# A two-layer decoder trunk on eight cores: four buffers for the first rows, later clears and casts, the first out-projection weights kept in the MLP tile

## The diff under test

- The first item's rows c=2 and c=3 are normalised into a part of `aT` instead of the two `ub` buffers in turn; the waits of their squares for earlier transposes are gone with that.
- The clears of `S`, `Sb0`, `tails`, `dc` and the ones follow `pre(0)` on VectorE; only the identity's cast stays ahead of it.
- GpSimd waits for the second block of rows before its first DMA.
- The whole-tensor casts of `convw` and `dskip` move from the first steps to groups 5 and 6 of item 0. Item 0 takes both of them, group by group, straight from float32 through GpSimd's queue.
- Item 0's 8 out-projection units are loaded once, one for each group, into `aT`, and serve both halves of its out-projection. They no longer pass through ring A and are not written back then; their first use in the ring is now item 1.
- The string RUNS is new from its 27th character on.

```diff
--- before.py
+++ after.py
@@ -24,39 +24,39 @@
 
 
 RUNS = (
-    "PPPPPPPPXXXPXXXXXXXXXXXXXXXXXYXYXXYYXXYYYXYXYXXXXYPXXXXXYYXXYYXYXXYXYXYXXXYXXXYXYXXXXYXYYXXXYYYXXYYXXXYXYXXXXYXXXXYYYX"
...
+    "PPPPPPPPXXXPXXXXXXXXXXXXXXYXYXYXXXYXYYXYXXXXXXXXXYXYXXYXXYYXYXXXYXYXYYYXYYXXYXXXXXXYXXYYYXYXXXYXYYYXXXXXXXYYXXXXXXYXPY"
...
     "BBBBBBBBBBBBBBBBBBBBBBBBBBBBBBBBBBBBBBBBBBBBBBBBBBBBBBBBBBBBBB"
 )
 
@@ -329,7 +329,8 @@
         ev_set, dn_set, rsd_set = count("ev_set"), count("dn_set"), count("rsd_set")
         cs_out = count("cs_out")
         cs_in = [count("cs_in%d" % i) for i in range(2)]
-        di_in = count("di_in")
+        di_in, di_first = count("di_in"), count("di_first")
+        out_first = count("out_first")
         pe = count("pe")
         init_v, init_a, init_p = count("init_v"), count("init_a"), count("init_p")
         ssa_set, sq_sum = count("ssa_set"), count("sq_sum")
@@ -357,6 +358,16 @@
 
         hrow = [hbuf[2 + c // 2][:, c % 2 * 512:c % 2 * 512 + 512] for c in range(NCH)]
 
+        def out_unit(i):
+
+            return aT[:, 4 * i:4 * i + 4, :].rearrange("p a t -> p (a t)")
+
+        def u_buf(key, c):
+
+            if key == ("a", 0) and c >= 2:
+                return aT[:, 2 * c - 4:2 * c - 2, :].rearrange("p a t -> p (a t)")
+            return ub[c % 2]
+
         def per_head(col, c, n=4):
 
             return col.unsqueeze(3).broadcast_to([128, c, n, 64])
@@ -401,7 +412,7 @@
                 bk = ps.take(E, "A", ("ut", key, c), (ut_set, (key, c))).bitcast(BF16)
                 E.wait_ge(u_set, (key, c))
                 for f in range(8):
-                    m = e.transpose(bk[:, f * 128:(f + 1) * 128], ub[c % 2][:, f * 128:(f + 1) * 128], ident_b)
+                    m = e.transpose(bk[:, f * 128:(f + 1) * 128], u_buf(key, c)[:, f * 128:(f + 1) * 128], ident_b)
                 pe.inc(m, ("ut", key, c))
 
             def pre(k):
@@ -425,7 +436,11 @@
                     if item + 1 < NITEM:
                         E.wait_ge(ut_set, (("a", item + 1), 3))
                     for i in range(nu):
-                        wi, w3 = weights(lane, 2, u0 + i)
+                        if item:
+                            wi, w3 = weights(lane, 2, u0 + i)
+                        else:
+                            w3 = out_unit(i).rearrange("p (k j) -> p k j", k=2)
+                            E.wait_ge(out_first, i)
                         for kk in range(2):
                             for c in (2 * pr, 2 * pr + 1):
                                 for half in range(2):
@@ -444,7 +459,8 @@
                             pe.inc(m, ("o", lane, item, pr))
                         else:
                             pe.inc(m, ("ow", lane, item, pr, i))
-                        weights_done(lane, wi)
+                        if item:
+                            weights_done(lane, wi)
                         yield
 
                 def src_ready(lane, item, f):
@@ -505,7 +521,7 @@
                         weights_done("A", wi)
                     yield
                 bk = [ps.take(E, "A", ("cv", t, g, i), (xc_set, (t, g, i))) for i in range(4)]
-                E.wait_ge(*((cw_in, (t, g)) if g or t else (cw_first, 0)))
+                E.wait_ge(*((cw_in, (t, g)) if t else (cw_first, g)))
                 E.wait_ge(xr_dve, (t, g, "head"))
                 E.wait_ge(xr_act, (t, g, 2))
                 E.wait_ge(xr_dve, (t, g, 3))
@@ -574,7 +590,7 @@
                 def intra(p):
                     bk = ps.take(E, "A", ("ya", t, g, p), (yi_set, (t, g, p, "sum")))
                     E.wait_ge(xb_act, (t, g, p))
-                    E.wait_ge(di_in, (t, g))
+                    E.wait_ge(*((di_in, (t, g)) if t else (di_first, g)))
                     E.wait_ge(mt_set, (t, g, 3))
                     for cc in range(2):
                         c = 2 * p + cc
@@ -721,7 +737,7 @@
 
             def lane_p():
 
-                E.wait_ge(init_v, "zeros")
+                E.wait_ge(init_v, "ident")
                 yield from pre(0)
                 yield from dt_product(0)
                 yield from dt_turned(0)
@@ -784,11 +800,9 @@
 
             def pre_chunk(key, c, hb, arrived):
                 E.wait_ge(*arrived)
-                if c >= 2:
-                    E.wait_ge(pe, ("ut", key, c - 2))
-                elif key != ("a", 0):
-                    E.wait_ge(pe, ("ut", before(key), c + 2))
-                ssa_set.inc(e.activation(ub[c % 2], hb, AF.Square, scale=1.0 / 32.0, accum_out=ssa[:, c:c + 1]), (key, c))
+                if key != ("a", 0):
+                    E.wait_ge(pe, ("ut", key, c - 2) if c >= 2 else ("ut", before(key), c + 2))
+                ssa_set.inc(e.activation(u_buf(key, c), hb, AF.Square, scale=1.0 / 32.0, accum_out=ssa[:, c:c + 1]), (key, c))
 
             def pre(k):
                 key = ("a", k)
@@ -1056,7 +1070,7 @@
         def vector_lanes(e, E):
             def u_chunk(key, c, hb):
                 E.wait_ge(rsa_set, (key, c))
-                u_set.inc(e.tensor_scalar(ub[c % 2], hb, rsa[:, c:c + 1], None, ALU.mult), (key, c))
+                u_set.inc(e.tensor_scalar(u_buf(key, c), hb, rsa[:, c:c + 1], None, ALU.mult), (key, c))
 
             def ut_chunk(key, c, uT, norm):
                 E.wait_ge(pe, ("ut", key, c))
@@ -1412,15 +1426,15 @@
             def lane_p():
 
                 E.wait_ge(cst_in, 0)
-                m = e.tensor_copy(ident_b, cst[:, C_ID:C_ID + 128])
-                for tile, v in ((ones_f, 1.0), (ones_b, 1.0), (S, 0.0), (Sb0, 0.0), (tails, 0.0), (dc, 0.0)):
-                    m = e.memset(tile, v)
-                init_v.inc(m, "zeros")
+                init_v.inc(e.tensor_copy(ident_b, cst[:, C_ID:C_ID + 128]), "ident")
                 E.wait_ge(init_a, "nA")
                 init_v.inc(e.tensor_scalar(nA, nA, -1.0, None, ALU.mult), "nA")
                 E.wait_ge(init_v, "nA")
                 E.wait_ge(pcols_in, 0)
                 yield from pre(0)
+                for tile, v in ((ones_f, 1.0), (ones_b, 1.0), (S, 0.0), (Sb0, 0.0), (tails, 0.0)):
+                    m = e.memset(tile, v)
+                init_v.inc(m, "zeros")
                 yield from dt_product(0)
                 yield from dt_turned(0)
                 E.wait_ge(prep_in, 0)
@@ -1473,8 +1487,6 @@
                     if k == 0 and s == 1:
                         ind_in.inc(e.dma_start(out=rhsG, in_=ind_d[:, 0:1024]), "rhs", 16)
                         ind_in.inc(e.dma_start(out=lhsG, in_=ind_d[:, 1024:1280]), 0, 16)
-                        cw_cast.inc(e.dma_start(out=cwb_d.rearrange("g p f -> (g p) f"), in_=cw_d.rearrange("g p f -> (g p) f")), 0, 16)
-                        di_cast.inc(e.dma_start(out=db_d.rearrange("g p f -> (g p) f"), in_=di_d.rearrange("g p f -> (g p) f")), 0, 16)
                     if 1 <= s < 5:
                         pre_chunk(("a", k), s - 1)
                     yield
@@ -1537,7 +1549,23 @@
                 u = U_CAST + 8 * (t - 2) + g
                 if U_CAST <= u < NU:
                     cast_out.inc(e.dma_start(out=wb_d[u], in_=ws_d[u]), u, 16)
-                for _ in range(13):
+                if (t, g) == (0, 5):
+                    cw_cast.inc(e.dma_start(out=cwb_d.rearrange("g p f -> (g p) f"), in_=cw_d.rearrange("g p f -> (g p) f")), 0, 16)
+                if (t, g) == (0, 6):
+                    di_cast.inc(e.dma_start(out=db_d.rearrange("g p f -> (g p) f"), in_=di_d.rearrange("g p f -> (g p) f")), 0, 16)
+                for _ in range(5):
+                    yield
+                if t == 0:
+                    if g == 0:
+                        E.wait_ge(pe, ("ut", ("a", 0), 3))
+                    out_first.inc(e.dma_start(out=out_unit(g), in_=ws_d[U_OUT + g]), g, 16)
+                    if g:
+                        E.wait_ge(pe, ("ya", 0, g - 1, 1))
+                    di_first.inc(e.dma_start(out=DI.rearrange("p j q -> p (j q)"), in_=di_d[g]), g, 16)
+                    if g < 7:
+                        E.wait_ge(pe, ("cv", 0, g, 3))
+                        cw_first.inc(e.dma_start(out=cwd.rearrange("p a b -> p (a b)"), in_=cw_d[g + 1]), g + 1, 16)
+                for _ in range(8):
                     yield
 
             def ssd_b(t, g):
@@ -1580,8 +1608,9 @@
 
             def lane_p():
 
+                init_p.inc(e.memset(mhalf, -0.5), 0)
+                E.wait_ge(h_in[1], ("pre", 0, 1))
                 wdt_in.inc(e.dma_start(out=wdt.rearrange("p a b -> p (a b)"), in_=wdt_d[:, :]), 0, 16)
-                init_p.inc(e.memset(mhalf, -0.5), 0)
                 cw_first.inc(e.dma_start(out=cwd.rearrange("p a b -> p (a b)"), in_=cw_d[0]), 0, 16)
                 E.wait_ge(init_p, 0)
                 yield from pre(0)
@@ -1763,11 +1792,11 @@
                                      (t, g, "r", i) if i == 0 else (t, g), 16)
                 for _ in range(9 - late):
                     yield
-                if g or t:
+                if t:
```

(46 more changed lines are left out.)

## The computation

```python
def reference(x, ...):
    h = x
    for i in range(2):
        u = rms_norm(h, mix_pre_norm[i])
        mix = ssd_mixer(u, ...) if i == 0 else swa_sink_attention(u, ...)
        h = h + rms_norm(mix, mix_post_norm[i])
        f = jnp.square(jax.nn.relu(rms_norm(h, ffn_pre_norm[i]) @ w_up)) @ w_down   # 1024 -> 4096 -> 1024
        h = h + rms_norm(f, ffn_post_norm[i])
    return h

def ssd_mixer(u, ...):
    z, xbc, dt_raw = split(u @ w_in)                       # 2048, 4096 and 32 columns
    xs, bmat, cmat = split(silu(causal_depthwise_conv(xbc, conv_w, conv_b)))   # conv of width 4
    dt = softplus(dt_raw + dt_bias)
    y = ssd_chunked_scan(xs, dt, -exp(a_log), bmat, cmat)  # 8 groups of 4 heads, chunks of 128
    y = (y + d_skip * xs) * silu(z)
    return (rms_norm_per_group(y) * norm_w) @ w_out        # 2048 -> 1024
```

## Where the time went without the edit

| | |
|---|---|
| time, median of 3 | 3882.07 us (3878.98 to 4068.11) |
| profiled execution | 3877.77 us |
| span of the slowest core in it | 3876.0 us (the fastest 3869.5) |
| granted TensorE clock, mean of the cores | 0.978 to 0.982 of full speed |
| TensorE (PE) busy | 3562.5 us, 92% of the span |
| VectorE (DVE) busy | 2238.7 us, 58% |
| ScalarE (ACT) busy | 1860.8 us, 48% |
| PE busy in 200 to 300 us | 68.90 us, at a granted clock of 0.78 |
| PE busy in 300 to 400 us | 92.18 us, at 0.99 |
| PE busy in 3000 to 3876 us | 815.83 us, at 0.98 |

### Its profile

One profiled execution on the slowest core, in us unless ns is written; L12 is line 12 of the kernel. 1 busy time (PEld: TensorE's weight loads), 2 busy tenths in 40 slices (PEclk: granted clock), 3 DMA queues, 4 the chain that ended last, 5 costly groups with the idle time before them and its releaser, 6 DMA issues.

```text
span 3876.0 us, 81146 instructions; the slowest of 8 cores (3869.5 to 3876.0 us)
## 1 busy us (share of the span) xinstructions
PE 3562.5 (92%) x26251; PEld 1858.9 (48%) x26672; DVE 2238.7 (58%) x4440; ACT 1860.8 (48%) x4514; POOL 332.8 (9%) x694
## 2 busy tenths in 40 slices
PE   5878888999999999999999999989999999999997
PEld 2535545545545555555555544444444444444443
DVE  4646645656645655746646647475555647474641
ACT  3736636636635745645636734343333444343421
POOL 1111111100101001001010000000000000000000
PEclk8989999999999999999999999999999999999999
DMA  9977688765767567567565475646565655656464
GB/s 179 202 196 190 176 227 198 202 217 149 205 214 197 157 199 220 162 208 206 168 227 182 147 235 187 221 144 207 183 225 177 223 193 192 211 172 222 148 215 144
DMA packets 239866, 749.26 MB, mean 193 GB/s; under 512 B 31872, under 2 KB 51072, under 8 KB 238720
## 3 DMA queue, kind: packets, MB, share of 16 engines
...
## 4 chain that ended last, share of the span: by engine, by line
PE 68%; DVE 11%; issue 9%; ACT 7%; DMA 3%; POOL 1%; DVEq 1%; SPq 0%; ACTq 0%; POOLq 0%
PE ps L418 26%; PE ps L483 18%; PE ps L440 8%; PE ps L529 5%; ACT arena L954 2%; DVE sb_aT L1455 2%; PE ps L516 1%; ACT sb_rl L1038 1%; DVE sb_mr L1340 1%; PE ps L404 1%; DVE ps L1337 1%; PE ps L615 1%; PE ps L559 1%; DMA cum_r<-arena 1%; ACT sb_junk L782 1%
## 5 line engine op out<-in xcount | busy, mean ns | idle before, releaser
L418 PE MATMUL ps<-sb_uTB,sb_wB 128*128 128x512 bf16 x3928 | 920.1, 383 | 29.0 <-DVE sb_hbuf L1108 11.0
L483 PE MATMUL ps<-sb_wB,sb_aT 128*128 128x512 bf16 x3954 | 919.6, 381 | 16.0 <-issue 5.3
L418 PE MATMUL ps<-sb_uTA,sb_wA 128*128 128x512 bf16 x2613 | 616.7, 383 | 20.7 <-DVE sb_hbuf L1151 7.4
L418 PEld LDWEIGHTS ps<-sb_uTB,sb_wB 128*128 128x128 bf16 x4096 | 385.9, 99 | 463.5 <-issue 58.9
L483 PEld LDWEIGHTS ps<-sb_wB,sb_aT 128*128 128x128 bf16 x4096 | 388.0, 98 | 457.9 <-issue 36.1
L1455 DVE TENSOR_TENSOR sb_aT<-sb_rl,ps 128x512 bf16<-128x512 bf16 x512 | 341.5, 683 | 271.5 <-ACT sb_rl L1038 270.9
L418 PEld LDWEIGHTS ps<-sb_uTA,sb_wA 128*128 128x128 bf16 x2688 | 257.2, 98 | 311.4 <-issue 43.7
L954 ACT ACTIVATE arena<-ps,sb_negm 128x128 bf16<-128x128 f32 x512 | 180.9, 365 | 447.5 <-DVE sb_esk L1344 435.0
L1038 ACT ACTIVATE sb_rl<-ps 128x512 bf16<-128x512 f32 x512 | 299.4, 601 | 191.6 <-PE ps L418 146.3
L440 PE MATMUL ps<-sb_wA,arena 128*128 128x512 bf16 x1500 | 351.7, 384 | 15.4 <-DMA sb_wA<-wstream 6.4
L1144 DVE SCALAR_TENSOR_TENSOR ps<-ps,sb_rsp,sb_wpost 128x512 f32<-128x512 f32 x128 | 90.4, 752 | 427.8 <-POOL sb_rsp L1527 427.8
...
## 6 DMA issues: line engine op xcount, KB each, us to landing
sb_wB<-wbf SPq DMA_DIRECT2D x480, 512.0 KB, 4.2
sb_wA<-wbf SPq DMA_DIRECT2D x400, 512.0 KB, 5.4
sb_hbuf<-x SPq DMA_DIRECT2D x64, 512.0 KB, 7.5
h<-sb_hbuf SPq DMA_DIRECT2D x64, 512.0 KB, 5.2
sb_hbuf<-h SPq DMA_DIRECT2D x128, 256.0 KB, 5.4
sb_hbuf<-h SPq DMA_DIRECT2D x64, 512.0 KB, 6.3
wbf<-wstream POOLq DMA_DIRECT2D x42, 512.0 KB, 8.2
sb_wA<-wstream POOLq DMA_DIRECT2D x32, 512.0 KB, 10.7
```

The costliest lines, as they stand in the source:

```text
L418: m = e.matmul(bk, w3[:, f, j * 128:(j + 1) * 128], uT[:, f, :], start=(f == 0), stop=(f == 7))
L483: p = e.matmul(bk[c], aT[:, f, c * 128:(c + 1) * 128], w3[:, kk, :], start=(f == 0), stop=(f == 31))
```

## Measured

The edit cost 0.76% of the run time.

| | before | changed |
|---|---|---|
| time, median of 9 executions each | 3885.7 us | 3910.5 us |
| ratio, with its 95% interval | | 1.0076 (1.0061 to 1.009) |
| profiled execution | 3877.8 us | 3889.2 us |
| the same comparison again, median of the executions that count in its ratio | 3882.5 us | 3896.3 us, ratio 1.0041 (1.0027 to 1.0055) |
| median span of cores at a clock of 0.972 or more | 3870.1 us (taken beside runs A to C below) | 3883.7 us |

The change made the kernel slower.

A forecast was written before the change was run, and what follows sets the result against it. Before 300 us, in item 0, it took early row transposes and transfer waits of scan and out-projection as the limit, not PE; later PE. Terms -7, -4, -6, -2 and +3 sum to -16 us, from 3882 to 3866 us, range 3849 to 3882.

The forecast's parts named there:

- At the start, -7 us: Start of item 0: no clears before the first row, four buffers, less a little for GpSimd's later loads; -7 us.
- The wait for cum_r, -4 us: Early item 0: the product that waited 13.2 us for cum_r gains as the casts leave the DMA engines; -4 us.
- The out-projection of item 0, -8 us: Item 0's out-projection: 6.4 us of waits for streamed weights go, -6 us, and a clock that falls less, -2 us.
- Item 1 pays the first loads, +3 us: Item 1: first loads and write-backs of the out-projection units beside a filled PE, and GpSimd's longer waits; +3 us.
- more waits ahead of its loads: GpSimd's queue: more waits stand ahead of its loads, counted together with item 1's first loads and write-backs as +3 us.
- The strongest way to the other side: Items 1 and 2: new table and extra float32 traffic leave PE waiting for weights, 30 us, giving 3896 us.

The follow-up runs named there:

- runs A to C: A: changed kernel, first wB loads at step 260 instead of 150, 3882.9 us; B: kernel before with new RUNS, 3899.5 us; C: changed kernel with old RUNS, 3905.8 us.

## Afterwards

### Why the prediction was wrong

The main cause: between the convolutions of groups 3 and 7 of item 0 (111 to 229 us in it) the changed kernel goes from 12 us ahead of the kernel before to 20 us behind, a loss of 32 us that the 12 us gained by then don't cover. Two things make it, and each was shown by itself. The larger is the new order of steps: put alone into the kernel before, it cost 18 us between these marks (0.5 to 18.1 us behind), with PE waiting 15.1 us instead of 4.4 for results of the scan, and made its cores at a clock of 0.972 or more 21 us slower (3891.2 against 3870.1 us); giving 84 of its 3956 steps the old order took back about 13 of the 21, and the waits were at 4.4 us again. The other is GpSimd's queue: item 0's conv weights now travel in it, and group 6's were issued behind 3712 KB of other loads and casts. PE waited 10.7 us for them, 26.8 us when the new code ran with the old order of steps, and not at all with four large loads moved out from ahead of them or with the weights put back into SyncE's queue; either of these left a loss of some 21 us instead of 32. The two don't add up. With both taken back (the four loads later and the 84 steps in the old order) the kernel was still 0.21% slower than the one before, as the conv weights were 13.2 us late again. No version that was run is faster than the kernel before.

What the prediction counted, step by step. A figure with a sign in brackets is how far a version is behind (+) the kernel before at a mark, in us.

- *At the start, -7 us, from clears moved and four buffers.* Right in its direction, half its size: the first weight product began 3.2 us earlier. The clears stood ahead of the first row's multiplication, but with them gone (that of `dc`, 0.48 us, is in fact dropped and not moved) it waited 8.88 us for GpSimd, whose new wait for the second block of rows and whose nine issues stand ahead of the scale that it computes. The forecast counted GpSimd's later start as later loads, and not as a later scale.
- *The wait for cum_r, -4 us, as the casts leave the first steps.* Right, and undersized: 13.2 us became 6.6. The wait itself came after the cast of convw had landed (at 47 us); it was the store of cum_r, 96 KB issued at 41.23 us, that met the two casts: it took 21.8 us to land, and 5.2 without them. With the casts put back beside the loads into aT the wait became 19.9.
- *The out-projection of item 0, -8 us, from weights that lie in aT.* Right up to the end of item 0: the new code with the old order recovers 10 us between group 7 and the end of that out-projection (+23.3 to +13.1), and the changed kernel recovers 14 us on the new order in the old code (+18.1 to +30.4 there, +20.4 to +18.8 here).
- *Item 1 pays the first loads, +3 us.* This term was too small. With the old order the new code lost 14 us between the two out-projections (+13.1 to +26.7), and the kernel with the new order alone, whose first loads lie in item 0, made up 12 us there where the changed one made up 3. So the term is 9 to 14 us and not 3. In item 1 PE waited 7.8 us for streamed weights, and before it waited 1.9 us for weights from the bf16 copies: these 5.9 us are seen as waits, the rest is not. In size, what keeping the weights in aT won in item 0 was given back in item 1; that the cost of the first use moved there with it is the reading that fits. The waits of PE from 490 to 620 us, of the changed kernel and of the one before:

```profile
PE ps L455 <- DMA sb_wA<-wstream: 7.8, 3, 3.4
```

```profile
PE ps L440 <- DMA sb_wA<-wbf: 1.9, 1, 1.9
```

- *The step that failed: the sum had no term for groups 4 to 7 of item 0, and none for the new order.* GpSimd's queue had been named only as "more waits ahead of its loads", within 3 us. The diff showed that conv weights needed within one group of their issue went into the queue in which four wB loads and now a 1 MB cast stand: 11 of the 32 us lost there. And the forecast took the new order as neutral, where alone it cost 18 us between groups 3 and 7, and about half a per cent by the cores at a clock of 0.972 or more (its ratio of whole executions, 1.0022, has an interval that takes in 1).
- *The strongest way to the other side, PE waiting for weights in items 1 and 2 through the table and the float32 traffic.* The direction was right, and the order of steps was rightly named, but not the place: the changed kernel was 18.8 us behind at the end of item 0's out-projection and 15.9 at the end of item 1's. Of the float32 traffic it was not the amount that was shown to cost, but its place in GpSimd's queue.

The Trainium skill, "DMA: Bandwidth & Descriptors", section "SWDGE vs HWDGE vs iDMA", says that a transfer that casts has to be issued from GpSimd, and its section "Two DMAs through the same engine are not ordered" that within one queue of a DMA engine descriptors start in order. The trace agrees: taking item 0's conv weights from float32 put them into that queue, and there what was issued from 155 to 165 us landed in the order of issue, group 6's conv weights last, 34.7 us after theirs, where the median of item 0's eight such loads is 6.0 us.

What stays open: some 7 us of the new order's cost outside the 84 steps. With the new order and no wait for conv weights the changed code still lost 21 us from group 3 to group 7, where the new order alone lost 18 in the old code. Some 11 of the 18 are PE's longer waits for the scan's results; how much of the rest is the lower clock that goes with them was not told apart.
